# Moving the low halves of the gated activations from VectorE to GpSimd in the spend-only steps

**Trace summary.** The page is one execution under the profiler, slowest core; times in us unless marked ns, Lnnn a source line. Parts: engine busy times, 40 slices in busy tenths (PEclk is TensorE's granted clock), DMA queues, the critical chain, the costliest instruction groups (busy, mean ns, idle before and its releaser), DMA issues.

```text
span 2193.3 us, 50079 instructions
## 1 busy us (share of the span) xinstructions
PE 2113.1 (96%) x19768; PEld 1902.3 (87%) x19768; DVE 1549.5 (71%) x2872; ACT 1070.0 (49%) x1817; POOL 374.4 (17%) x182
## 2 busy tenths in 40 slices
PE   8988999999999999999898999999999999999997
PEld 7877999999888988888697889999998889888885
DVE  6646796588887559955575458956988885698555
ACT  5544455444444444455454344554444444444544
POOL 0021699200000000000000226992000000000000
PEclk9899999999999999999998999999999999999999
DMA  6212445444444544455332123454434445444551
GB/s 262 77 42 97 137 171 182 164 153 144 168 171 170 193 170 152 166 194 195 133 140 93 42 97 135 173 189 156 151 143 170 171 171 196 167 153 170 193 192 67
DMA packets 46620, 335.08 MB, mean 153 GB/s; under 512 B 5168, under 2 KB 5296, under 8 KB 6320
## 3 DMA queue, kind: packets, MB, share of 16 engines
q1 hardware_dynamic: 46512, 333.61, 42.2%
HBM read 332.54 MB, written 1.05 MB: 152 GB/s over the span
## 4 chain that ended last, share of the span: by engine, by line
PE 83%; POOL 6%; issue 6%; DVE 3%; ACT 1%; DMA 1%; POOLq 0%; SPq 0%; ACTq 0%
PE PS L1638 32%; PE PS L1609 26%; PE PS L1294 9%; POOL low L433 6%; PE PS L1627 4%; PE PS L1310 3%; PE PS L1474 1%; PE PS L1523 1%; PE PS L1512 1%; PE PS L1623 1%; PE PS L1445 1%; DMA ring<-in_w_slabs 1%; ACT high L457 1%; PE PS L1342 0%; PE PS L1393 0%
## 5 line engine op out<-in xcount | busy, mean ns | idle before, releaser
L646 ACT CAST high<-ring 128x1024 fp32r<-128x1024 f32 x512 | 535.8, 1048 | 524.0 <-PE PS L1609 405.7
L1609 PE MATMUL PS<-hTh,high 128*128 128x256 f32 x2048 | 589.0, 288 | 14.4 <-ACT GA L650 11.0
L1609 PE MATMUL PS<-hTl,high 128*128 128x256 f32 x2048 | 577.5, 282 | 0.0
L1609 PE MATMUL PS<-hTh,low 128*128 128x256 f32 x2048 | 577.4, 282 | 0.0
L1061 DVE TENSOR_TENSOR low<-ring,high 128x1024 fp32r<-128x1024 f32 x416 | 505.9, 1217 | 26.5 <-ACT high L646 18.5
L1609 PEld LDWEIGHTS PS<-hTh,high 128*128 128x128 f32 x2048 | 386.0, 188 | 20.7 <-ACT GA L650 9.8
L1609 PEld LDWEIGHTS PS<-hTl,high 128*128 128x128 f32 x2048 | 385.9, 188 | 1.2
L1609 PEld LDWEIGHTS PS<-hTh,low 128*128 128x128 f32 x2048 | 385.8, 188 | 0.0
L1638 PE MATMUL PS<-high,WH 128*128 128x512 f32 x1024 | 322.5, 396 | 0.0
L1638 PE MATMUL PS<-low,WH 128*128 128x512 f32 x1024 | 316.1, 390 | 0.0
L1638 PE MATMUL PS<-high,WL 128*128 128x512 f32 x1024 | 315.5, 389 | 0.0
(11 more groups left out here) (257 smaller groups left out, 2959.4 us busy)
## 6 DMA issues: line engine op xcount, KB each, us to landing
ring<-in_peer_slabs SPq DMA_DIRECT2D x256, 1024.0 KB, 4.8
ring<-in_w_slabs SPq DMA_DIRECT2D x58, 1024.0 KB, 4.8
xres<-in_x SPq DMA_DIRECT2D x2, 512.0 KB, 4.3
out<-obuf SPq DMA_DIRECT2D x2, 512.0 KB, 2.6
cst<-in_consts SPq DMA_DIRECT2D x1, 680.0 KB, 10.3
praw<-in_p_t SPq DMA_DIRECT2D x1, 512.0 KB, 15.0
gfin<-in_g_final SPq DMA_DIRECT2D x1, 512.0 KB, 5.9
vec<-in_vecs SPq DMA_DIRECT2D x1, 356.0 KB, 7.2
```

The source lines that it names most:

```text
L646: act.copy(high[:, (c0[L] + j) % DEEP], ring[:, place, half * D:(half + 1) * D]).then_inc(part_hi, 1)
L1609: ins = mm(PS[:, 6 + j % 2, 0:SEQ], u[:, b, ks], h[:, k], start=n == 0, stop=n == 3 * KT - 1)
```

**Starting point.**

| What | Before |
|---|---|
| median of 3 runs | 2188.28 us |
| profiled execution | 2195.23 us, span 2193.3 us |
| PE (TensorE) busy | 2113.1 us, 96% |
| DVE (VectorE) busy | 1549.5 us, 71% |
| ACT (ScalarE) busy | 1070.0 us, 49% |
| POOL (GpSimd) busy | 374.4 us, 17% |
| `WL` on DVE, L1155 | 256 times, 107.5 us, 420 ns each |

**Reference program.**

```python
u = jnp.take(u_tab, ex, axis=0)
act = jax.nn.gelu(jnp.einsum('thkd,td->thk', u, hx), approximate=False) * gx
vv = jnp.take(v_tab, ex, axis=0)
return jnp.einsum('thk,thkd->td', act, vv)
```

**Change tried.** The 80 `WL` of each layer that belong to steps which only spend are made by GpSimd, in two loops at the end of its work of the layer, in the same order and with the same operands; VectorE no longer makes them. They have a semaphore of their own, `late_w_lo`, on which `spend` waits in these steps; the count of `w_lo` shrinks to 48 a layer. VectorE keeps the 48 of the steps that also make.

```diff
--- before.py
+++ after.py
@@ -286,7 +286,7 @@
         bd_ready, bexp_ready, slot_ready, slot_ps, slot_T = (sem(n) for n in ("bd_ready", "bexp_ready", "slot_ready", "slot_ps", "slot_T"))
         parts_made, repeated = sem("parts_made"), sem("repeated")
         is_i2_made, hots_made, spread_ps, gates_summed, gated = (sem(n) for n in ("is_i2_made", "hots_made", "spread_ps", "gates_summed", "gated"))
-        ga_ready, w_hi, w_lo, peer_ps = (sem(n) for n in ("ga_ready", "w_hi", "w_lo", "peer_ps"))
...
@@ -435,6 +435,18 @@
                 with pool.Fori(0, POOL_U // 8) as i:
                     for j in range(8):
                         split_tile(j % 2, j // 2 % RING, c0[L] + 8 * i + j, j)
+
+                def split_w(s, at, j):
+
+                    pool.wait_ge(w_hi, NSUB * L + 1 + s)
+                    pool.tensor_tensor(WL[:, j % 2:j % 2 + 1], GA[:, bass.ds(at, 1)], WH[:, j % 2:j % 2 + 1].bitcast(F32), ALU.subtract).then_inc(late_w_lo, 1)
+
+                with pool.Fori(JOINT // 8, HELD // 8) as i:
+                    for j in range(8):
+                        split_w(8 * i + j, 8 * i + j, j)
+                with pool.Fori(0, JOINT // 8) as i:
+                    for j in range(8):
+                        split_w(8 * i + (j + HELD), 8 * i + j, j)
                 norm(3 * L + 2)
 
...
@@ -719,7 +731,7 @@
 
                 def step(i, j, s, spreading=True):
 
-                    act.wait_ge(w_lo, NSUB * L + 1 + s)
+                    act.wait_ge(w_lo, JOINT * L + 1 + s)
                     split_uv(i, j + 2, 0)
                     gelu(s, j)
...
@@ -1205,29 +1217,24 @@
                     split_uv(s + 1, s % RING + 1, 1)
                     split_w(s + 1, s + 1, s + 1)
                 split_vv(0, 0)
-                split_w(JOINT, JOINT, JOINT)
                 dve.wait_ge(ga_ready, NSUB * (L + 1))
 
-                def last_chunk(n, j, place, last=False):
+                def last_chunk(n, j, last=False):
                     split_vv(n + 1, j + 1)
                     if not last:
                         one_hots(n + (2 * NGROUPS + 1), (j + 1) % 2, 2)
                     apply_gates(n + 2 * NGROUPS, n, j % 2, 2)
-                    split_w(n + (JOINT + 1), place, j + 1)
 
                 with dve.Fori(0, NGROUPS // 8 - 1) as i:
                     for j in range(8):
-                        last_chunk(8 * i + j, j, 8 * i + (j + JOINT + 1))
+                        last_chunk(8 * i + j, j)
                 for j in range(8):
-                    n = NGROUPS - 8 + j
-                    last_chunk(n, j, place_of(n + JOINT + 1), j == 7)
+                    last_chunk(NGROUPS - 8 + j, j, j == 7)
                 with dve.Fori(NGROUPS // 8, HELD // 8 - 1) as i:
                     for j in range(8):
                         split_vv(8 * i + (j + 1), j + 1)
-                        split_w(8 * i + (j + JOINT + 1), 8 * i + (j + JOINT + 1 - HELD), j + 1)
                 for j in range(7):
                     split_vv(HELD - 8 + j + 1, j + 1)
-                    split_w(NSUB - 8 + j + 1, place_of(NSUB - 8 + j + 1), j + 1)
                 for k in range(4):
                     split(projection_tile(L, "ple", k))
 
@@ -1627,10 +1634,13 @@
                             ins = mm(PS[:, 4 + b, t * width:(t + 1) * width], hot1[:, b, t], hot2[:, b, part, t, 0:width], start=part == 0, stop=part == 2)
                     ins.then_inc(spread_ps, 1)
 
-                def spend(e, j, b, low_sem, low_count):
+                def spend(e, j, b, low_sem, low_count, w_late=False):
 
                     pe.wait_ge(low_sem, low_count)
-                    pe.wait_ge(w_lo, NSUB * L + 1 + e)
+                    if w_late:
+                        pe.wait_ge(late_w_lo, HELD * L + 1 - JOINT + e)
+                    else:
+                        pe.wait_ge(w_lo, JOINT * L + 1 + e)
                     b = (c0[L] + b) % DEEP
                     for tb in range(TB):
                         for w, v in ((WH, high), (WH, low), (WL, high)):
@@ -1677,10 +1687,10 @@
                 with pe.Fori(JOINT // 4, (JOINT + NGROUPS) // 4) as i:
                     for j in range(4):
                         spread(4 * i + (j + 2 * NGROUPS - JOINT), j % 2, 2)
-                        spend(4 * i + j, j, j, low_dve, v0[L] + (JOINT + 1) + 4 * i + j)
+                        spend(4 * i + j, j, j, low_dve, v0[L] + (JOINT + 1) + 4 * i + j, w_late=True)
                 with pe.Fori((JOINT + NGROUPS) // 4, NSUB // 4) as i:
                     for j in range(4):
-                        spend(4 * i + j, j, j, low_dve, v0[L] + (JOINT + 1) + 4 * i + j)
+                        spend(4 * i + j, j, j, low_dve, v0[L] + (JOINT + 1) + 4 * i + j, w_late=True)
 
                 for n in range(4):
                     ins = mm(PS[:, n], zeros[:], cst[:, 0:512], start=False, stop=True, skip_group_check=True)
```

More of the change, by code:

```diff
@@ L288, in hybrid_encoder @@
         is_i2_made, hots_made, spread_ps, gates_summed, gated = (sem(n) for n in ("is_i2_made", "hots_made", "spread_ps", "gates_summed", "gated"))
-        ga_ready, w_hi, w_lo, peer_ps = (sem(n) for n in ("ga_ready", "w_hi", "w_lo", "peer_ps"))
+        ga_ready, w_hi, w_lo, late_w_lo, peer_ps = (sem(n) for n in ("ga_ready", "w_hi", "w_lo", "late_w_lo", "peer_ps"))
         sgm_ready, ple_sum = (sem(n) for n in ("sgm_ready", "ple_sum"))
```

**Predicted.** VectorE, waiting on GpSimd, was to set the 32 spreading steps at 3.58 to 3.73 us against TensorE's 3.44: 9 to 19 us over two layers, less 1 or 2 of lead, giving 2202 us (2189 to 2214, 8 in 10).

**Outcome.** Run time went up by 0.68%.

The kernel after the change takes 2205.2 us (median of 5 runs, 2198.85 to 2207.25), the kernel before 2188.36 us (5 runs). The ratio is 1.0068 with a 95% interval of 1.005 to 1.0086, so 11 to 19 us slower. The profiled execution has a span of 2203.1 us.

What follows compares the result with a forecast made beforehand.

Steps and rivals of the forecast that it cites:

- Both engines were full in the spreading steps: First 32 of 80 steps a layer: TensorE starts steps 3.44 us apart without a hole, VectorE back to back at 3.47.
- The work comes back as standing time: Same 32 steps: VectorE waits during GpSimd's subtraction, losing 0.45 to 0.6 us a step, against 0.34 us of work removed.
- The sum: VectorE's step of 3.58 to 3.73 us exceeds TensorE's by 0.14 to 0.29: 9 to 19 us over 32 steps, two layers.
- 1 or 2 us of lead: Amount subtracted from the 9 to 19 us loss of the 32 gate-spreading steps in two layers.
- The gain that could be given back: In the 32 gate-spreading steps, without VectorE's low half: only 0.03 us a step, 2 us over two layers.
- Hiding behind the gate product: In the 32 gate-spreading steps, VectorE's PSUM-reading product may hide part of its wait: 0.45 instead of 0.6 us lost.
- The 48 plain steps: Other 48 steps a layer: a chain delay costs nothing; low halves are due a whole step later, VectorE has idle time.

**Why the prediction was right, and where its terms were off.**

The main cause of the loss, 17 us between the medians and 13 us counted between TensorE's rows: in the 32 steps of each layer that spread gates and spend, VectorE stands still for about 0.55 us while GpSimd does its subtraction. VectorE thereby takes 3.69 us a step, TensorE needs 3.44, and TensorE waits for VectorE's one-hots. (The 48 steps behind them, which only spend, are called plain.) Put into a kernel in which none of the 80 moved low halves is made or waited for, a GpSimd subtraction of constant tiles alone raised the time from 2189.72 to 2201.72 us.

**Both engines were full in the spreading steps.** Right. TensorE took 3.44 us a step and VectorE 3.47, back to back, before the change. TensorE was the limit: with the 80 low halves of a layer left out altogether the time was 2189.72 us against 2186.94, ratio 1.0 (0.9986 to 1.0015).

**The work comes back as standing time.** The forecast read this from a cast of 0.29 us that took 1.55 beside a GpSimd subtraction, and took 0.45 to 0.6 us a step. It was 0.55: the small one-hot comparison went from 0.34 to 0.89 us. That row was of a cast, which has one input; that instructions with two would wait as well was carried over, and the runs bear it out. The size owes something to luck: a quarter of a 2.39 us subtraction gave 0.60, but GpSimd alone takes 0.74 at a quarter of the columns, and 0.60 happens to be what it needs once the VectorE instruction that it waits for has ended (in one step VectorE's weight split ended at 847.17 and GpSimd's subtraction at 847.77). VectorE gives away 0.34 us with the low half and gets 0.55 of standing still, net 3.47 - 0.34 + 0.55 = 3.68 us. The Trainium skill, "SBUF — State Buffer", section "Who interferes with whom", states that a VectorE instruction with two SBUF inputs contends with a GpSimd instruction that reads SBUF, and that this contention is an exclusive lock. The trace agrees: one VectorE instruction in a step was 0.55 us longer, the others kept their durations, and GpSimd itself took 1.42 us where it takes 0.74 with VectorE idle (from 960.49 us in a plain step).

**The sum.** The forecast had 0.14 to 0.29 us a step over TensorE's own 3.44, and 2202 us. In the first layer 31 steps of VectorE took 923.38 - 809.08 = 114.30 us, 3.69 each, which is 7.66 us more than the 106.64 that TensorE needs for as many; 6.48 was lost, so about 1.2 us of lead, by which VectorE was ahead at the start, was used up first, and TensorE's first four steps were still 3.44 us apart. The forecast had taken 1 or 2 us of lead for both layers together; it was 2.4. The two layers lost 13.0 us in these steps and about 0.5 each behind them, 14 in all; the medians say 16.8, with an interval of 11 to 19. The last 3 us are not told from noise.

**The gain that could be given back.** The forecast allowed 2 us for VectorE's 0.03 us a step over TensorE. That term was mis-sized: it is nothing. TensorE's 31 steps took 106.64 us with the low halves on VectorE and with none made at all, and a lead of about 1.2 us is enough for 31 times 0.03.

**Hiding behind the gate product.** The forecast lowered its loss from 0.6 to 0.45 us because the gate product reads one operand from PSUM. Such overlap exists. In the kernel before, a pair of VectorE sums with one operand in PSUM ran inside a GpSimd product of two SBUF tiles, which lasted from 132.98 to 135.34, and took the 0.75 us that the same pair takes at 141.20, when GpSimd's next product has ended (at 141.19):

```profile
132.98 2.36 POOL L419 TENSOR_TENSOR Mt<-prods,cst 128x1024 f32<-128x1024 f32 x1 [0.55 <-PE PS L1503]
...
133.83 0.75 DVE L970 TENSOR_TENSOR XT<-XT,PS 128x256 f32<-128x256 f32 x2 [4.24 <-PE PS L1512]
...
141.20 0.75 DVE L970 TENSOR_TENSOR XT<-XT,PS 128x256 f32<-128x256 f32 x2 [0.18 <-PE PS L1512]
```

In the steps of the change nothing was hidden all the same: the gate product took 0.54 us before and after, and in all 31 steps of both layers GpSimd asked not during it but during the weight split or a one-hot, and waited for the end of it.

**The 48 plain steps.** The forecast said that they cost nothing, because the low half is due a whole step later. That holds within all but the first of them: TensorE kept 2.72 us a step. With GpSimd in these steps alone the time was 2189.36 us, ratio 1.001 (1.0 to 1.002). At the passage into them, though, TensorE waits once for GpSimd, and the term put at nothing was about 0.4 us a layer: in the first layer, from the first high-half product behind the last spread to that of the next step, 926.84 - 923.66 = 3.18 us passed where it was 2.82, 0.36 us more. With GpSimd's subtraction there but nobody waiting for it, the whole stretch behind the last spread took 140.27 us, against 140.67 after the change and 140.19 before it.

```profile
923.66 0.70 PE L1648 MATMUL PS<-high,WH 128*128 128x512 f32 x2
...
926.84 0.73 PE L1648 MATMUL PS<-high,WH 128*128 128x512 f32 x2 [0.17 <-POOL WL L442]
```

**What to carry to other kernels.**

Before moving a two-input operation from VectorE to GpSimd, look in the trace for a place where both work and see whether a VectorE instruction ends just behind GpSimd's: then the move frees VectorE only of the difference between its own time for the work and the time for which GpSimd's instruction holds it up, which here was negative (0.34 against 0.55 us). Move such work only where VectorE has idle time, as in the plain steps, and there ask first whether anything is won: here TensorE was the limit, and leaving the work out gave nothing. Where two engines are both full, here at 3.44 and 3.47 us a step, 0.2 us added to the one that only just keeps up is paid on nearly every step once its lead is gone, here after four.

**What was not expected of the hardware.**

How long GpSimd's 256-column subtraction lasts depends on when it asks: 0.74 us in all but the first two plain steps of a layer, 1.4 us on average in the spreading steps, from 0.84 to 1.6. In those steps it ended about 0.6 us behind the VectorE instruction that was running when it asked, as at 847.17 and 847.77 us, so the rest of its row is the wait for that instruction. VectorE's loss did not follow that figure. It was about 0.55 us a step whether the small comparison (0.34 to 0.89), the second one-hot (0.68 to 1.23) or the third (0.75 to 1.30) was the one held, as these rows of VectorE in the first steps of the second layer show:

```profile
1907.54 1.30 DVE L1144 TENSOR_TENSOR hot<-is_i,repeats 128x1152 bf16<-128x1152 bf16 x1
...
1914.31 1.23 DVE L1140 TENSOR_TENSOR hot<-iota_half,repeats 128x1024 bf16<-128x1024 bf16 x1
...
1917.73 0.89 DVE L1137 TENSOR_TENSOR is_i<-iota_half,repeats 128x384 bf16<-128x384 bf16 x1
```
